# Merging the last two column tiles of an FFN up-projection into one tile of two PSUM banks

## The diff under test

The last two tiles of `CT`, 512 and 16 input columns, become one of 526 input and 524 output columns. Its gate half and its value half each take two neighbouring banks, by `nb2()`; for each of the 8 slices of the contraction a matmul of 512 columns is followed by one of 14 columns with the same weights. The ScalarE, VectorE and GpSimd operations of the merged tile run once over 524 columns, across both banks. The three pairs of SBUF buffers grow from 512 to 528 columns each, and `mixer_c`, which keeps its five tiles, uses the same buffers.

```diff
-    CG = [scr_f32(6144, 512), scr_f32(7168, 512)]
-    CV = [scr_f32(8192, 512), scr_f32(9216, 512)]
-    SG = [scr_f32(10240, 512), scr_f32(11264, 512)]
+    CG = [scr_f32(6144 + i_ * 1056, 528) for i_ in (0, 1)]
+    CV = [scr_f32(6144 + i_ * 1056, 528) for i_ in (2, 3)]
+    SG = [scr_f32(6144 + i_ * 1056, 528) for i_ in (4, 5)]
...
-                for ti, (h0, hn, nout) in enumerate(CT):
-                    bg, bv = nb(), nb()
-
-                    def mm(e, wb=wb, h0=h0, hn=hn, bg=bg, bv=bv):
+                for ti, (h0, hn, nout) in enumerate(CT[:3] + [(1530, 526, 524)]):
+                    merged = hn > 512
+                    if merged:
+                        bg, bv = nb2(), nb2()
+                    else:
+                        bg, bv = nb(), nb()
+
+                    def mm(e, wb=wb, h0=h0, hn=hn, bg=bg, bv=bv, merged=merged):
                         ins = None
-                        for c in range(8):
-                            e.matmul(bank(bg, hn), lhsT=wb[:, c * 128:(c + 1) * 128], rhs=H[:, c, h0:h0 + hn],
-                                     start=(c == 0), stop=(c == 7))
-                        for c in range(8):
-                            ins = e.matmul(bank(bv, hn), lhsT=wb[:, 1024 + c * 128:1024 + (c + 1) * 128],
-                                           rhs=H[:, c, h0:h0 + hn], start=(c == 0), stop=(c == 7))
+                        for (bb_, wo) in ((bg, 0), (bv, 1024)):
+                            for c in range(8):
+                                lt = wb[:, wo + c * 128:wo + (c + 1) * 128]
+                                ins = e.matmul(bank(bb_, min(hn, 512)), lhsT=lt, rhs=H[:, c, h0:h0 + min(hn, 512)],
+                                               start=(c == 0), stop=(c == 7))
+                                if merged:
+                                    ins = e.matmul(bank(bb_ + 1, hn - 512), lhsT=lt, rhs=H[:, c, h0 + 512:h0 + hn],
+                                                   start=(c == 0), stop=(c == 7))
                         return ins
-                    S.op("pe", mm, [tok] + blks("H", range(8), h0, h0 + hn), [("ps", bg), ("ps", bv)])
+                    pall = (lambda bb_: [("ps", bb_), ("ps", bb_ + 1)]) if merged else (lambda bb_: [("ps", bb_)])
+                    S.op("pe", mm, [tok] + blks("H", range(8), h0, h0 + hn), pall(bg) + pall(bv))
...
-                            [("ps", bb), "fcw", "fcb"], [(nm, sl)])
+                            pall(bb) + ["fcw", "fcb"], [(nm, sl)])
...
-                            [("ps", bb), (nm, sl), "fcw"], [(nm, sl)])
+                            pall(bb) + [(nm, sl), "fcw"], [(nm, sl)])
...
-    MM_ = [scr_f32(6144, 512), scr_f32(7168, 512)]
-    TMP = [scr_f32(8192, 512), scr_f32(9216, 512)]
-    CC = [scr_f32(10240, 512), scr_f32(11264, 512)]
+    MM_, TMP, CC = CG, CV, SG
```

## What the kernel has to compute

```python
def dwconv3(x, w, b):
    xp = jnp.pad(x, ((0, 0), (1, 1), (0, 0)))
    return xp[:, :-2] * w[0] + xp[:, 1:-1] * w[1] + xp[:, 2:] * w[2] + b

def conv_ffn(h, w_up, conv_w, conv_b, w_down):
    hu = dwconv3(h @ w_up, conv_w, conv_b)
    g = hu[..., :D_FF]
    val = hu[..., D_FF:]
    return (jax.nn.silu(g) * val) @ w_down

# in each of the two layers
x = x + mixer(rmsnorm(x, norm_mix[l]))
h = rmsnorm(x, norm_ffn[l])
x = x + conv_ffn(h, w_up[l], ffn_conv_w[l], ffn_conv_b[l], w_down[l])
```

## Where the time went without the edit

| | before |
|---|---|
| time, median of 2 runs | 4292.78 us |
| range of the runs | 4290.3 to 4295.26 us |
| the profiled execution's own time | 4293.01 us |
| its span, slowest core (core 2) | 4291.5 us |
| spans of the 8 cores | 4257.5 to 4291.5 us |
| TensorE matmul (PE) busy | 3557.5 us, 83% |
| VectorE (DVE) busy | 2586.7 us, 60% |
| ScalarE (ACT) busy | 2217.0 us, 52% |
| GpSimd (POOL) busy | 609.3 us, 14% |
| up matmuls, L826 and L829, 512 columns | 660.2 and 667.8 us busy |
| up matmuls, L826 and L829, 16 columns | 30.6 and 30.3 us busy |
| outer taps on VectorE, L840 and L844, 510 columns | x704 each, mean 745 and 749 ns |
| outer taps on VectorE, L840 and L844, 14 columns | x176 each, mean 223 and 232 ns |
| middle tap on ScalarE, L836, 510 and 14 columns | x704 and x176, mean 767 and 351 ns |
| Silu on ScalarE, L848, 510 and 14 columns | x352 and x88, mean 629 and 215 ns |

### One profiled run, no edit

The page is one execution under the profiler, slowest core; times in us unless marked ns, Lnnn a source line. Parts: engine busy times, 40 slices in busy tenths (PEclk is TensorE's granted clock), DMA queues, the critical chain, the costliest instruction groups (busy, mean ns, idle before and its releaser), DMA issues.

```text
span 4291.5 us, 65104 instructions; the slowest of 8 cores (4257.5 to 4291.5 us)
## 1 busy us (share of the span) xinstructions
PE 3557.5 (83%) x19831; PEld 1798.6 (42%) x20184; DVE 2586.7 (60%) x4711; ACT 2217.0 (52%) x3304; POOL 609.3 (14%) x620
## 2 busy tenths in 40 slices
PE   3888696787999979799998496779999699799995
PEld 1444585443444434344443243434444244344443
DVE  4777453546677655476676512647667555677675
ACT  4787455746455443364455615636444433555444
POOL 3222000001122100022221000003222100122220
PEclk9999666888999989899998798889999899899997
DMA  5777321131212331322222533141322321312223
GB/s 162 226 228 214 105 79 56 65 99 50 79 46 68 85 87 50 94 57 80 71 64 65 184 138 104 42 113 47 85 76 58 90 74 55 83 49 71 74 64 112
DMA packets 465125, 392.18 MB, mean 91 GB/s; under 512 B 14352, under 2 KB 430608, under 8 KB 462992
## 3 DMA queue, kind: packets, MB, share of 16 engines
q1 hardware_dynamic: 454032, 354.43, 28.2%
q0 software_dynamic: 10752, 33.56, 2.1%
HBM read 354.39 MB, written 33.55 MB: 90 GB/s over the span
## 4 chain that ended last, share of the span: by engine, by line
PE 48%; DVE 17%; ACT 12%; issue 11%; DMA 9%; POOL 2%; DVEq 1%; ACTq 0%; SPq 0%; POOLq 0%
PE PS L804 17%; DVE SCR L840 7%; DVE SCR L844 5%; PE PS L826 4%; PE PS L829 4%; ACT SCR L836 4%; DMA SCR<-xa_s 4%; PE PS L630 3%; PE PS L892 3%; PE PS L895 3%; PE PS L898 3%; PE PS L774 3%; ACT SCR L767 2%; PE PS L686 2%; POOL BR L851 2%
## 5 line engine op out<-in xcount | busy, mean ns | idle before, releaser
L804 PE MATMUL PS<-BR,WBF 128*128 128x512 bf16 (+1 forms) x4702 | 883.1, 343 | 75.3 <-DVE XR L808 27.8
L283 ACT CAST WBF<-WST 128x2048 bf16<-128x2048 f32 (+4 forms) x338 | 420.7, 1249 | 677.1 <-PE PS L804 532.3
L826 PE MATMUL PS<-HR,WBF 128*128 128x512 bf16 (+1 forms) x3420 | 690.8, 337 | 63.6 <-DVE SCR L844 56.4
L851 POOL TENSOR_TENSOR BR<-SCR 128x510 bf16<-128x510 f32 (+1 forms) x440 | 466.3, 1060 | 1807.3 <-DVE SCR L844 1013.2
L840 DVE SCALAR_TENSOR_TENSOR SCR<-PS,fcw_s,SCR 128x510 f32<-128x510 f32 (+1 forms) x880 | 563.4, 640 | 226.8 <-ACT SCR L836 222.8
L829 PE MATMUL PS<-HR,WBF 128*128 128x512 bf16 (+1 forms) x3488 | 698.1, 338 | 1.7
L808 DVE TENSOR_TENSOR XR<-PS,XR 128x512 f32<-128x512 f32 (+1 forms) x800 | 449.6, 584 | 392.7 <-PE PS L804 384.0
L804 PEld LDWEIGHTS PS<-BR,WBF 128*128 128x128 bf16 x4800 | 405.5, 98 | 553.6 <-issue 124.5
L844 DVE SCALAR_TENSOR_TENSOR SCR<-PS,fcw_s,SCR 128x510 f32<-128x510 f32 (+1 forms) x880 | 568.1, 646 | 94.9 <-DVE SCR L840 4.5
L836 ACT ACTIVATE SCR<-PS,fcb_s,fcw_s 128x510 f32<-128x510 f32 (+1 forms) x880 | 557.5, 683 | 36.1 <-PE PS L829 36.1
L848 ACT ACTIVATE SCR<-SCR 128x510 f32<-128x510 f32 (+1 forms) x440 | 240.3, 546 | 479.0 <-DVE SCR L844 477.8
(11 more groups left out here) (107 smaller groups left out, 3748.5 us busy)
## 6 DMA issues: line engine op xcount, KB each, us to landing
WST<-w_up SPq DMA_DIRECT2D x176, 512.0 KB, 5.2
SCR<-xa_s SPq DMA_DIRECT2D x128, 512.0 KB, 4.9
WST<-w_down SPq DMA_DIRECT2D x96, 320.0 KB, 3.2
WST<-w_down SPq DMA_DIRECT2D x64, 384.0 KB, 3.6
WST<-w_in_c SPq DMA_DIRECT2D x48, 512.0 KB, 6.5
F_s<-SCR POOLq DMA_DIRECT2D x128, 128.0 KB, 4.4
SCR<-F_s SPq DMA_DIRECT2D x4, 4096.0 KB, 15.6
WST<-w_out_ab SPq DMA_DIRECT2D x32, 512.0 KB, 4.3
```

What stands on the lines that cost most here:

```text
L283: S.op("act", lambda e, s=s, n=ncols: e.copy(out=WBF[s][:, 0:n], in_=WST[s][:, 0:n]), [("wst", s, pi) for pi in range(3)], [("wbf", s)] + ...
L804: ins = e.matmul(bank(b, tn), lhsT=wb[:, k * 128:(k + 1) * 128], rhs=rhs_fn(k, t0, tn), start=(k == 0), stop=(k == nk - 1))
L826: e.matmul(bank(bg, hn), lhsT=wb[:, c * 128:(c + 1) * 128], rhs=H[:, c, h0:h0 + hn], start=(c == 0), stop=(c == 7))
L851: S.op("pool", lambda e, sl=sl, nout=nout, slot=slot, h0=h0: e.tensor_tensor(out=BIG[:, slot, h0:h0 + nout], in0=SG[sl][:, 0:nout], in1=CV ...
```

## Timing with the edit

Run time went down by 2.9%.

The change made the kernel faster by 2.9%: the ratio of after to before is 0.9711, with a 95% interval of 0.970 to 0.9722. The medians are 4290.99 us before (10 runs) and 4169.38 us after (11 runs), 121.6 us less; the forecast was 4235, with a range of 4200 to 4290. In some executions of every kernel a whole die ran at a lower clock; the ratios leave these out, and so do the times given for the experiments.

What follows compares the result with a forecast made beforehand. The prediction took VectorE and ScalarE to bound the first up pairs of each FFN, with the gain limited to TensorE's waits: most of 56.4 us, some of 15.0, a little drain, about 58; 4292.8 - 58 = 4235 us, range 4200 to 4290.

Steps and rivals of the forecast that it cites:

- What bounds the kernel: First run of up pairs of each FFN: VectorE and ScalarE set the pace, 15.92 us a pair against TensorE's 14.2.
- What the change does to the loop: VectorE loop of an up pair: 15.92 - 0.9 + 0.1 - 0.6 = 14.5 us, nearly TensorE's own 14.2.
- 0.6 of wait less: VectorE's idle time behind the weight cast in each up pair shrinks from 2.44 to about 1.8 us.
- The sum: Gain bounded by TensorE's waits: most of 56.4 us, some of 15.0 us, a little drain; about 58 us together.
- a drain: At the ends of the stages: a little of it counted in the gain, with no size of its own.
- The way to end slower: Alternating 512- and 14-column matmuls expose weight loads: 0.07 us for each of 16 in 88 pairs, 99 us; about 4334 us.
- The range: Whole kernel: 4200 to 4290 us around an expected 4235 us.

## Review

### Why the prediction had the mechanism right and the size wrong

**The main cause.** The merged evictions shortened the loop of VectorE and ScalarE in the FFN's up stages from 15.92 to 14.50 us a pair, beside TensorE's own 14.26, so that TensorE hardly waits any more. Over the four FFNs, up to their last down-projections, TensorE's idle time fell on core 0 from 95.6 to 1.5 us and its busy time by 23.0, together 117.1 us and the whole gain of that core, whose span fell by 114.1 (the median time by 121.6). With the evictions split again and the matmuls left as changed, the kernel took about 4299 us (4291 before, 4169 after). With the evictions merged and the matmuls in their old order it was 3.1% faster than before (ratio 0.969). With the kernel before and nothing moved but the weight cast, cut into two halves that fill ScalarE's idle time, it took 4172.5 to 4177.0 us: another way to shorten the same loop, to 14.06 us, and the same gain.

**What bounds the kernel (right, but placed too narrowly).** The prediction put the limit of the up stages on VectorE and ScalarE, at 15.92 us a pair, with TensorE at 14.2, and read 1.7 us of wait from that. These numbers held. But it saw them only in the first run of up pairs of each FFN. On core 0 these first runs gained 28.3 us, the later runs of up pairs 36.2, and the down-projections between them 52.6.

**What the change does to the loop (right).** It forecast 14.5 us, by 0.9 us of small operations less, 0.1 more for longer ones and 0.6 of wait less. Measured were 14.50 us and a wait of 1.8 us for 2.44. A merged operation costs 763 ns against 749 and a separate one of 232.

**The sum (wrong, and this is the step that failed).** "The gain is thus bounded by the waits": the prediction took most of one wait of TensorE, at the up matmuls, 56.4 us, some of another, at the down matmuls, 15.0 us, and a little of a drain, 58 us together, where 121.6 came. What it priced far too low is the down-projections: some of 15.0 us there, where 52.6 us went. It had the better number in hand and did not use it: its own fall of the loop, from 15.92 to 14.5 us, over 88 pairs is 125 us. The most that any shorter loop could give is 88 pairs at 1.66 us over TensorE's pace, 146 us.

Two things hid the gain from the sum. First, VectorE carried its lag into the down-projections, where TensorE waited under other names: 27.8 us for banks that VectorE's additions had not released, and 12.3 us for the weight cast. With these two the named waits are 111.5 us before (core 2), and 9.3 us are left of them after (core 5). Second, a part of the loss does not show as idle time. This is the kernel before where an up stage hands over to a down-projection (timeline, then stretches with the granted clock as third number from the end):

```profile
1124.74 3.49 PE L804 MATMUL PS<-BR,WBF 128*128 128x512 bf16 x9 [2.62 <-DVE XR L808]
```

```profile
1120.00:1124.00 4.00, 2.13 (x15) 0.91 (x13) 3.58 (x9) 1.95 (x6) 1.98 (x2) 1.00 0.00 0
1124.00:1128.00 4.00, 3.26 (x9) 1.22 (x10) 2.94 (x7) 1.33 (x2) 0.78 (x2) 0.57 0.56 153
```

TensorE is busy for 2.13 us of the first stretch and idle for 2.62 us across its end. Then the granted clock is 0.57, most of the stretch at the lower level, 1.2 GHz: the weight loads, one for each matmul, start 0.43 us apart there instead of 0.216, while the matmuls count as busy. By the mean granted clock of the whole FFN parts (0.986 before, 0.997 after) this is some 19 of the 23.0 us; the rest was not traced. The Trainium skill ("TensorE: Matmul & The Clock Gate", Part 1) says that the throttled clock is the default and that activity releases it; this trace agrees, with 0.57 behind the wait, where the changed kernel shows 1.00 over two whole FFNs up to their last down-projections. Whether the low clock adds to the loss or only fills what would otherwise be a wait was not tried by itself, but the second is likelier: with the evictions split again the mean clock was 0.994, so 12 us of full speed were lost to it instead of 25, and the parts took as long as before. Their lengths go with the loop: 1864.0 us at 15.92 before, 1866.5 at 15.84 with the evictions split, 1873.9 at 16.16 with four extra VectorE operations in the loop. Near TensorE's own pace of 14.26 us they hardly move: 1746.9 at 14.50 after the change, 1745.7 at 14.36 with the matmuls in their old order, 1751.0 at 14.06 with the cast in halves. With the four extra operations in VectorE's wait they took 1758.8, at 14.43 in the pair that was read.

**The way to end slower (did not happen).** It priced each of the 16 small matmuls, now between large ones, at 0.07 us for an exposed weight load, a price that none of its rows gives. A pair of one with 14 and one with 512 columns took 0.25 us, where a 512-column one alone takes 0.216 (1.73 us for 8), so the small one costs about 0.03. In the kernel before, eight small ones in a run stood 0.20 us ahead of the next eight, 0.025 each. The Trainium skill ("TensorE: Matmul & The Clock Gate", section "Wait — 56ns, not 53.3ns?") gives about 25 ns as the least distance between the starts of two matmuls, however small; the trace agrees.

**The range.** Its lower end, 4200, was set by the named waits, and the measured 4169 lies under it. By the fall of its own loop, 4293 less 125 us, the forecast would have been 4168 us, and with the bound of 146 us the range would have reached to about 4147.

### What to carry to other kernels

When one engine is held up by the loop of others, size the gain by how far the longer period falls, times the number of rounds (here 1.42 us by 88, 125 us for 117 measured), with the difference to the other engine's period as the bound, and use the list of waits only to check it: the loss also stands in the stage behind, under other lines, and in busy time at a lower clock. An operation that holds up the others in its engine's queue, such as the weight cast here, is worth moving to where its engine idles (1.13 us after the middle taps of each tile), but its reader sets a deadline, and spread over four tiles instead of two it missed that, and the kernel took 4386.0 us. Once the loop is within 0.3 us of TensorE's period, as here, a shorter loop brought nothing more: 14.06 us gave no more than 14.50.

### What the runs showed that was not expected

- A 14-column `scalar_tensor_tensor` on VectorE with both inputs in SBUF took 1.20 to 1.35 us instead of 0.23 when it met GpSimd's multiplication of two SBUF tiles (1.27 us), and ended with it. The Trainium skill ("SBUF — State Buffer", section "Who interferes with whom") says that VectorE with two SBUF inputs contends with a GpSimd instruction that reads SBUF, and that the order of issue decides who blocks. The trace of the run that put four such extra operations at the second tile of each pair agrees, with GpSimd's start at 1041.06, VectorE's at 1041.16 and both ends at about 1042.35. The outer taps, with one input in PSUM, keep their 0.75 us beside the same multiplications.
- VectorE reads a tile that lies across two banks at no visible price: 524 columns in 763 ns, 510 in one bank in 749 before the change.
